# Softmax normalisation ahead of the weight split, and a decode plan in two paces, in a hybrid decoder step

**Trace summary.** How to read it: one execution, slowest core, us unless ns; L and a number is a source line. 1 busy time by engine, 2 the same in 40 slices (tenths; PEclk the granted TensorE clock), 3 DMA queues, 4 the chain that set the end, 5 groups by cost and what they waited for, 6 DMA issues and landing times.

```text
span 1010.4 us, 23560 instructions
## 1 busy us (share of the span) xinstructions
PE 981.7 (97%) x7911; PEld 960.8 (95%) x7911; DVE 775.5 (77%) x2777; ACT 392.8 (39%) x893; POOL 60.8 (6%) x122
## 2 busy tenths in 40 slices
PE   7999999999999999999999999999999999999995
PEld 7999999999989999989999998999999999999995
DVE  6682277777889878999998867699995786588874
ACT  6772222223323323323232433222444365555552
POOL 0100000000000000000110000000000200000002
PEclk9999999999999999999999999999999999999998
DMA  9963289989988988887877677996662424334424
GB/s 280 301 182 111 66 265 272 291 250 272 275 217 257 275 229 261 257 226 229 255 220 233 192 244 206 244 328 202 182 188 67 147 75 147 104 98 145 126 85 169
DMA packets 298870, 206.44 MB, mean 204 GB/s; under 512 B 62976, under 2 KB 252022, under 8 KB 298102
## 3 DMA queue, kind: packets, MB, share of 16 engines
q1 hardware_dynamic: 247598, 197.52, 64.7%
q10 hardware_dynamic: 51152, 7.42, 4.4%
HBM read 193.12 MB, written 11.76 MB: 203 GB/s over the span
## 4 chain that ended last, share of the span: by engine, by line
PE 72%; DVE 12%; DMA 6%; issue 6%; ACT 2%; SPq 1%; POOL 0%; ACTq 0%; DVEq 0%; POOLq 0%
PE z L1158 54%; PE z L1184 9%; DVE v_acc L1980 3%; DVE w_lo L1750 2%; DMA pages<-in_cache_mem_k_dram 2%; DMA pages<-in_cache_k_win_dram 2%; PE s_ps L1217 1%; DVE pages L1952 1%; PE o_ps L1254 1%; ACT w_hi L1415 1%; DMA pages<-in_cache_v_diff_dram 1%; DVE turned L1990 1%; PE s_ps L1090 1%; PE t_ps L1244 1%; PE t_ps L1204 1%
## 5 line engine op out<-in xcount | busy, mean ns | idle before, releaser
L1158 PE MATMUL z<-act_hi,w_hi 128*128 128x260 f32 (+1 forms) x2048 | 442.8, 292 | 0.9 <-DVE w_lo L1750 0.7
L1158 PE MATMUL z<-act_hi,w_lo 128*128 128x260 f32 (+1 forms) x2048 | 422.5, 283 | 0.0
L1158 PE MATMUL z<-act_lo,w_hi 128*128 128x260 f32 (+1 forms) x2048 | 421.8, 282 | 0.0
L1158 PEld LDWEIGHTS z<-act_hi,w_hi 128*128 128x128 f32 x2048 | 323.1, 189 | 9.6 <-issue 3.4
L1158 PEld LDWEIGHTS z<-act_lo,w_hi 128*128 128x128 f32 x2048 | 319.9, 188 | 0.0
L1158 PEld LDWEIGHTS z<-act_hi,w_lo 128*128 128x128 f32 x2048 | 319.8, 188 | 0.0
L1415 ACT ACTIVATE w_hi<-w_raw 128x512 fp32r<-128x512 f32 x302 | 186.1, 627 | 251.0 <-PE z L1158 186.2
L1750 DVE TENSOR_TENSOR w_lo<-w_raw,w_hi 128x512 fp32r<-128x512 f32 x302 | 206.3, 686 | 99.7 <-ACT w_hi L1415 99.4
L1952 DVE CUSTOM_DVE_ANT_0 pages<-pages,q_bc 128x128 f32<-128x128 f32 x640 | 143.7, 285 | 32.3 <-DMA pages<-in_cache_k_win_dram 12.5
L1980 DVE SCALAR_TENSOR_TENSOR v_acc<-pages,dec_a,v_acc 128x256 f32<-128x256 f32 x224 | 93.6, 477 | 1.8 <-DMA pages<-in_cache_v_diff_dram 1.6
L1545 ACT ACTIVATE probs<-probs,st_n 128x128 f32<-128x128 f32 (+3 forms) x48 | 26.8, 559 | 96.6 <-DVE st_n L1891 96.6
(11 more groups left out here) (238 smaller groups left out, 1066.1 us busy)
## 6 DMA issues: line engine op xcount, KB each, us to landing
w_raw<-in_w_in_dram SPq DMA_DIRECT2D x224, 256.0 KB, 4.8
pages<-in_cache_k_diff_dram SPq DMA_DIRECT2D x128, 256.0 KB, 5.4
pages<-in_cache_v_diff_dram SPq DMA_DIRECT2D x128, 256.0 KB, 3.6
w_raw<-in_w_out_dram SPq DMA_DIRECT2D x64, 256.0 KB, 2.7
w_raw<-in_w_mem_kv_dram SPq DMA_DIRECT2D x32, 256.0 KB, 6.8
cat<-in_x_prompt_dram SPq DMA_DIRECT2D x8, 1024.0 KB, 5.8
q_bc<-q_rows_dram SPq DMA_DIRECT2D x32, 256.0 KB, 6.8
pages<-in_cache_mem_k_dram SPq DMA_DIRECT2D x16, 256.0 KB, 6.6
```

The source lines that it names most:

```text
L1158: last = nc.tensor.matmul(zb[:, bank, 0:b - a], lhs[:, w], rhs[:, kt, a:b], start=(kt == 0 and m == 0), stop=(kt == KT - 1 and m == 2))
```

**Starting point.**

| | before |
|---|---|
| median of 3 runs | 1013.65 us |
| profiled execution's own time | 1012.19 us |
| its span | 1010.4 us |
| TensorE busy | 981.7 us (97%) |
| VectorE busy | 775.5 us (77%) |
| ScalarE busy | 392.8 us (39%) |
| granted TensorE clock, mean | 0.996 |
| `split_lo` on raw weights, VectorE | 302 x 0.686 us |
| one key segment (`dk` has 4) | 0.285 us |
| one value segment (a paged `dv` has 2) | 0.477 us |

**Task.**

```python
hp = rms_norm(yp, g_norm[l])
qd, kd, vd, gd, qw, kw, vw, gw, qm, gm = split_projection(hp, w_in[l])   # 2048 -> 7168 columns
od = diff_attn_prompt(qd, kd, vd, lam, slopes_diff)     # a = softmax_0 - lam * softmax_1, then a @ v
ow = dilated_prompt(qw, kw, vw, slopes_dil)
mk, mv = memory_kv(mem_prompt, g_mem_norm[l], w_mem_kv[l])
om = memory_attn(qm, mk, mv)
yp = yp + gated_merge(od, gd, ow, gw, om, gm, g_subln[l], lam_init, w_out[l], yp.dtype)
...
od = diff_attn_sample(qd, kd, vd, cache_k_diff[l], cache_v_diff[l], page_table, lam, slopes_diff)  # paged
ow = dilated_sample(qw, kw, vw, cache_k_win[l], cache_v_win[l], slopes_dil)
om = memory_attn(qm, cache_mem_k[l], cache_mem_v[l])
```

**Change tried.** On VectorE the job P of a slot now runs before `split_lo` of that slot. Of the decode units in a slot that also has a job C of the differential attention, only the first stays ahead of C; the others go to the end of the slot. The keys of group `MEMORY` now follow the second of the four pairs of samples of group 1's values (before: the third), those of `WINDOW` the third (before: the middle of the fourth). Units that come before the memory keys in the order now spread over the room up to the slot where the memory queries are there (`late_from`), the rest over what is left.

```diff
-LATE_KEYS = 2
+LATE_KEYS = (1, 2)
...
-    at = order.index(("do", (1, LATE_KEYS))) + 1
-    order[at:at] = order_late[0]
-    at = order.index(("dv", (1, 7, 3)))
-    order[at:at] = order_late[1]
+    for group, pair in enumerate(LATE_KEYS):
+        at = order.index(("do", (1, pair))) + 1
+        order[at:at] = order_late[group]
...
+    late_from = DONE[queries[MEMORY]] + 4
+    early = order[:order.index(("dk", (MEMORY, 0, 0)))]
+    n_early = sum(cost(*o) for o in early if o[0] in ("dk", "dv")) + fold_cost * sum(o[0] == "do" for o in early)
+    room_early = sum(room[first:late_from])
...
-            pace = (total - passed0) / (n_units - done0)
+            pace = room_early / n_early if s < late_from and g != MEMORY else (total - passed0) / (n_units - done0)
...
         waits = any(kind == "C" and STEPS[what][0] == "diff" for kind, what in jobs)
-        rank["dk"] = rank["dv"] = 3.5 if waits else 8
-        for kind, what in sorted(jobs, key=lambda j: rank.get(j[0], 6)):
+        ahead = next((job for job in jobs if job[0] in ("dk", "dv")), None) if waits else None
+        for kind, what in sorted(jobs, key=lambda job: 3.5 if job == ahead else rank.get(job[0], 6)):
...
                 if s == SLOT["mem", "spread"]:
                     memory_spread()
+                for kind, what, use in jobs:
+                    if kind == "P":
+                        step_probs(what, use)
                 if 2 <= s < N_SPLITS - AHEAD:
                     split_lo(s + AHEAD)
...
-                    elif kind == "P":
-                        step_probs(what, use)
```

**Outcome.** Run time went up by 1.3%.

| | before | after |
|---|---|---|
| median | 1013.58 us (1013.31 to 1014.28, 4 runs) | 1026.35 us (1025.35 to 1027.14, 4 runs) |
| ratio to before | | 1.0126, 95% interval 1.0113 to 1.0139 |
| profiled execution's own time, span | 1012.19 us, 1010.4 us | 1025.35 us, 1023.6 us |
| TensorE busy, idle (span less busy) | 981.7 us, 28.7 us | 987.1 us, 36.5 us |
| granted TensorE clock, mean | 0.996 | 0.990 |

Forecast were 1011.0 us and a range of 1007.5 to 1014.0 us. The span grew by 13.2 us: 7.8 us more idle time of TensorE and 5.4 us more busy time for the same 7911 instructions.

The account below looks back on a forecast made before the run. TensorE was taken to bound the kernel. Gains of 1.5 + 0.9 + 1.0 = 3.4 us, less 0.7 us, left 2.7 us: 1013.65 - 2.7 = about 1011 us, range 1007.5 to 1014.0 us.

Parts of the forecast that it names:

- the prize: All idle time of TensorE that has to do with the attention steps, put at some 10 us.
- three shorter waits: TensorE's waits for VectorE's probabilities (2.2 us), ScalarE-scaled ones (2.6), head output (2.8): expected gains 1.5, 1.0, 0.9 us.
- 16 value units leaving the crowded stretch: Third pair set's units, some 15 us of VectorE work; with one unit ahead of output, perhaps a third of 2.8 us saved.
- 0.7 us taken off for a denser late stretch: Deduction from the 3.4 us gain for what the denser late stretch gives back, leaving 2.7 us.
- strongest way to a slower kernel: 16 units fill the late stretch; memory and dilated steps' reciprocals and copies come later: 3 to 4 us; slower's chance 0.13.
- VectorE's 12.5 us of waiting for window key pages: Window keys' transfers can still hold VectorE at the reciprocal; perhaps 1 us of the 2.6 us wait goes.

**Why the prediction was wrong.**

The main cause: the new order of the decode units asks for the window keys faster, and for the memory keys earlier, than their queries can be fetched, and VectorE, which runs its jobs in order, holds back TensorE's weights and probabilities while it waits. With the old order and everything else of the change the kernel took 1005.6 us; with the new order 1026.4 us, some 20 us more. With the new order, but without fetching these queries, it took 1001.3 us; with a third query buffer, the same bytes and one page buffer fewer, 1012.6 us.

The mechanism, in numbers. Each sample of these groups has only two key units, and a sample's queries lie in one of two buffers. A fetch waits until the sample two places back is done. The sync engine's timeline of the kernel after shows the fetches for window samples, of which the first, third, fourth and sixth of the last six stand here (start us, us):

```profile
627.67 0.38 SPq L901 DMA_DIRECT2D q_bc<-q_rows_dram  x1
...
638.52 0.38 SPq L901 DMA_DIRECT2D q_bc<-q_rows_dram  x1
...
642.76 0.38 SPq L901 DMA_DIRECT2D q_bc<-q_rows_dram  x1
...
652.68 0.38 SPq L901 DMA_DIRECT2D q_bc<-q_rows_dram  x1
```

From each of the six to the next but one it is 9.9 to 10.9 us, so the buffers give one sample per 5.2 us. In the kernel before, the first, third and fifth:

```profile
621.95 0.38 SPq L898 DMA_DIRECT2D q_bc<-q_rows_dram  x1
...
633.02 0.38 SPq L898 DMA_DIRECT2D q_bc<-q_rows_dram  x1
...
643.19 0.38 SPq L898 DMA_DIRECT2D q_bc<-q_rows_dram  x1
```

It had no better rate, 10.2 to 11.1 us for two samples, 5.4 us for one. With a third buffer it does rise: the last six fetches then follow each other by 4.1 us on the mean, against 5.0 us in the kernel after. What differs is what the plan asks for: 16 window units in 12 slots before, in 9 slots after, mostly two in a slot.

An estimate from these rows: eight samples take 8 x 5.2 = 41.6 us. Nine slots of TensorE are 9 x 2.87 = 25.8 us (the 24 matmuls of a slot took 2.85 to 2.90 us in the chain of waits of the kernel after), so VectorE falls 15.8 us behind. The weight halves are made three slots ahead, 8.6 us; what is left, 7.2 us, TensorE must wait, and its wait for low halves there was 7.1 us. That the two agree so closely is luck: two of these slots ran partly at the low clock and took 4.5 and 5.4 us, which the estimate leaves out. Before, eight samples took 8 x 5.4 = 43.2 us against twelve slots, 34.4 us: VectorE fell some 8.8 us behind, about what the three slots hold.

The trace of the kernel before bears this out. Counted by slots, the low half that VectorE ended at 653.12 us is that of the slot which TensorE began at 653.27 us:

```profile
652.44 0.68 DVE L1750 TENSOR_TENSOR w_lo<-w_raw,w_hi 128x512 fp32r<-128x512 f32 x1
...
653.27 0.48 PE L1158 MATMUL z<-act_hi,w_hi 128*128 128x260 f32 x2
```

So the lead was just used up, and no wait of TensorE for a low half shows there. A rival is that the loads of the weights themselves, in the same queue as the fetches, made the low halves late; but from 540 to 700 us VectorE waited only 0.2 us for high halves of weights (0.9 us before).

The memory keys lose in another way: they are not thicker (16 units in 9 slots, in 8 before) but earlier. They now start in the very slot from which their queries can be fetched, four slots earlier than before, with every sample split over two slots. They stand, as before, among the memory steps of the prompt, whose reciprocals VectorE has to make in the slot itself. So their lateness reaches TensorE at once: 7.5 us of waiting for the scaled probabilities, 4.7 us of it in one piece. With the first pace kept for four slots more, which starts the memory and the window keys four slots later, TensorE idled 2.6 us in 550 to 650 us where it had idled 11.7 us, but the window keys, as thick as ever, then cost 6.6 us and one late probability 5.2 us, and the kernel still took 1020.6 us. With each sample's two units in one slot, and the start one slot later, it took 1017.0 us.

The steps of the prediction:

- It called the prize some 10 us of idle time and expected 3.4 us of it from three shorter waits. The mechanism was right and the size too small: the normalisation ahead of the weight split, and one decode unit ahead of a step's output, alone gave 6.5 us (1006.5 us). The three waits gave 4.6 us (7.6 to 3.0 us). Of the rest, a wait of 1.5 us for rows of queries copied by ScalarE also went, and 0.9 us more of waiting for low halves came; which of the two reorderings did what was not tried.
- It expected part of that from 16 value units leaving the crowded stretch ahead of the memory keys. It is the new order that moves them, and it gained hardly anything there: between 250 and 540 us TensorE waited 1.4 us for head outputs and VectorE's probabilities with all of the change, and 1.6 us with the reorderings alone (5.0 us before). The paces with the old order gave 1005.6 us, and the reorderings without them 1006.5 us: no gain that can be told apart.
- The step that failed is the 0.7 us taken off for a denser late stretch. It measured some 20 us. The prediction priced the 16 value units that move as VectorE work that finds room there. Work was not the limit: without the query fetches VectorE did all of it in place with 0.4 us of idle TensorE in 150 us. The limit is a rate, one sample per 5.2 us, behind a first fetch that cannot start earlier. The new order asks for the window keys at more than that rate, and for the memory keys as soon as they can be fetched at all.
- Its strongest way to a slower kernel named the right place (VectorE waiting for pages among the late keys, reciprocals coming late) and priced it at 3 to 4 us, with a time of about 1016 us (3 to 4 us on 1013.65 us would be 1016.7 to 1017.7 us). But it, too, put the cost down to work that fills the stretch, and VectorE was less busy there than before, 109.6 of 150 us against 116.6. It left out the low halves of weights, which come from the same engine, and the clock: of 13.2 us more span, 5.4 us are TensorE being busy longer for the same instructions.
- It took VectorE's 12.5 us of waiting for window key pages only as something that can hold up a reciprocal. That wait was a sign of a path with hardly any slack: at 653 us it had used up the three slots by which the weights are ahead.

On such a fetch the Trainium skill, "DMA: Bandwidth & Descriptors", section "Rules for kernel authors", says to issue a DMA early, compute meanwhile and wait late. This trace agrees: two buffers allow no earlier issue than the end of the sample two back, 6.5 us ahead of the landing, and a third one took VectorE's waits for these pages from 30.2 to 12.9 us.

Not settled: why three buffers stop at 1012.6 us and not at the 1001.3 us without fetches. With three buffers the first fetch still has no lead; with five page buffers VectorE's waits for key pages of the differential groups rose from 2.7 to 10.4 us; and at 685 to 695 us VectorE is then busy 9.7 of 10 us, mostly with value units, their sums, the window group's softmax and weight halves, while TensorE waits for a dilated step's probabilities (2.4 us); how much each costs was not tried. Nor is it shown whether the 4 MB that these fetches move have a share in the 1001.3 us.

**What to carry to other kernels.**

Where work of a strictly ordered engine waits for a ring of k buffers, compare the rate that the plan asks for with k over the round trip (release, fetch, landing), before counting busy time: moving other work behind it can turn a harmless wait into the longest one. A long wait on an engine that TensorE does not wait for yet is not slack: set it against the lead (here three slots, 8.6 us) by which that engine works ahead, and look how much of it is left. Two parts of one change can have opposite signs; here 6.5 us were won inside the slot and some 20 us lost in the order.

**What the runs showed of the hardware.**

Idle time cost more than itself. After TensorE had stood still from about 574 to 578 us its granted clock fell to 0.50, the 1.2 GHz level, for some 3 us, with 9 matmuls in 2 us where 16 to 19 are usual, and it was back at full speed at 584 us; after the wait at 655 to 658 us it was 0.50 from 658 to 664 us. The windows of 2 us read 0.50 or 1.00, or a mixture at the borders, which agrees with the two states that the Trainium skill tells of in "TensorE: Matmul & The Clock Gate", Part 1. TensorE was busy 5.4 us longer than in the kernel before, two fifths of the loss, while with the old order and the rest of the change its busy time was 980.3 us and the clock 0.997.
